# Down weights of a mixture-of-experts loop issued by ScalarE in a queue of its own

## What was changed

The four down transfers of the next item leave SyncE's loop and are issued by ScalarE after `scale_rows`. SyncE's loop issues slots 0 to 7. TensorE no longer frees down slots one by one. ScalarE's loop runs `items - 1` times with the transfers and the last item follows without them. The counts of `gu_done` and `gated` get an offset of 2.

```diff
             with sp.Fori(1, items) as i:
                 e = sp.value_load(meta_i[0:1, bass.ds(i, 1)], min_val=0, max_val=E - 1)
                 gu = w_gate_up[0, bass.ds(e, 1)].rearrange("e k n -> (e k) n")
-                dn = w_down[0, bass.ds(e, 1)].rearrange("e k n -> (e k) n")
-                for s in range(RING):
+                for s in range(KD):
                     if s == KD - 1:
-                        sp.wait_ge(gu_done, i * 2)
-                    elif s == RING - 1:
-                        sp.wait_ge(down_done, i)
+                        sp.wait_ge(gu_done, i * 2 + 2)
                     else:
-                        sp.wait_ge(slot_used, (i - 1) * (RING - 2) + s + 1 - (s > KD - 1))
-                    sp.dma_start(*slot_copy(s, gu, dn)).then_inc(s_slot[s], 16)
+                        sp.wait_ge(slot_used, (i - 1) * (KD - 1) + s + 1)
+                    sp.dma_start(*slot_copy(s, gu, None)).then_inc(s_slot[s], 16)
...
-            with ae.Fori(0, items) as i:
+            def item(i, more):
...
                 by_class(ae, cls, scale_rows)
+                if more:
+                    e = ae.value_load(meta_i[0:1, bass.ds(i + 1, 1)], min_val=0, max_val=E - 1)
+                    dn = w_down[0, bass.ds(e, 1)].rearrange("e k n -> (e k) n")
+                    for s in range(KD, RING):
+                        ae.dma_start(*slot_copy(s, None, dn)).then_inc(s_slot[s], 16)
+
+            last = items - 1
+            with ae.Fori(0, last) as i:
+                item(i, True)
+            item(last, False)
...
-                    if j % 2 == 1 and j < KF - 1:
-                        ins.then_inc(slot_used, 1)
                     return ins
```

More of the change, by code:

```diff
@@ L415, in split_low, with slot_copy @@
             eng.tensor_tensor(low(n), raw(n), high(n).bitcast(F32), ALU.subtract).then_inc(low_made, 1)
+        def slot_copy(s, gate_up, down):
+            if s < KD:
+                return ring[:, s, :], gate_up[s * P:(s + 1) * P, :]
+            j = 2 * (s - KD)
+            return (ring[:, s, :].rearrange("p (j n) -> p j n", j=2),
+                    down.rearrange("(j p) n -> p j n", p=P)[:, j:j + 2, :])
         @block.sync
@@ L444, in _ @@
                         sp.dma_start(xs[:, t, :], x[0, t * P:(t + 1) * P, :]).then_inc(s_x, 16)
[L446 to L451, removed]
             branches, outs = (y_done, 4 * PAIRS), [chunk_used(CHUNKS - PAIRS + c) for c in range(PAIRS)]
@@ L666, in _ @@
             ae.sem_inc(yrow_ready, 1)
+            ae.sem_inc(gu_done, 2)
+            ae.sem_inc(gated, 2)
             ae.dma_start(g1[:, :], norm1_g[0].rearrange("(k p) -> p k", p=P),
@@ L866, in gates_part @@
                     for h in range(2):
-                        ae.wait_ge(gu_done, 2 * i + h + 1)
+                        ae.wait_ge(gu_done, 2 * i + h + 3)
                         r = 2 if c == 1 and h == 1 else h
                         ae.copy(gu_tok[:, r, :], bank[:, r, :]).then_inc(gu_out_a, 1)
-                        ae.wait_ge(gated, 2 * i + h + 1)
+                        ae.wait_ge(gated, 2 * i + h + 3)
                         ae.activation(sg[:, 4 * h:4 * h + 4, 0:N], gate[:, 4 * h:4 * h + 4, 0:N], ACT.Sigmoid,
@@ L1282, in experts_part @@
                         if cls == 1 and h == 0:
-                            ve.wait_ge(gu_done, 2 * i + 1)
+                            ve.wait_ge(gu_done, 2 * i + 3)
                             ve.tensor_copy(gu_tok[:, 1, :], bank[:, 1, :]).then_inc(gu_out_b, 2)
                         if cls == 2:
-                            ve.wait_ge(gu_done, 2 * i + h + 1)
+                            ve.wait_ge(gu_done, 2 * i + h + 3)
                             ve.tensor_copy(gu_tok[:, 2 + h, :], bank[:, 2 + h, :]).then_inc(gu_out_b, 1)
```

## The program it belongs to

```
def expert_rows(args):
    xblk, e = args
    gu = xblk @ w_gate_up[e] + b_gate_up[e]        # 1024 x 2048, 8 MB an expert
    gate, up = gu[:, :D_EXPERT], gu[:, D_EXPERT:]
    gate = jnp.minimum(gate, SWIGLU_LIMIT)
    up = jnp.clip(up, -SWIGLU_LIMIT, SWIGLU_LIMIT)
    act = (up + 1.0) * (gate * jax.nn.sigmoid(SWIGLU_ALPHA * gate))
    return act @ w_down[e] + b_down[e]             # 1024 x 1024, 4 MB an expert
```

## Where the time went without the edit

| | before |
|---|---|
| median of 3 runs | 1596.39 us |
| the profiled execution's own time | 1600.15 us |
| its span | 1598.1 us |
| mean granted TensorE clock | 0.966 |
| TensorE busy | 1464.5 us (92%) |
| ScalarE busy | 425.3 us (27%) |
| bytes moved | 470.31 MB, mean 294 GB/s |
| SyncE's transfer queue (q1) | 452.58 MB, 72.2% of 16 engines' span |

### Profiler output for the unedited kernel

One profiled execution on the slowest core, in us unless ns is written; L12 is line 12 of the kernel. 1 busy time (PEld: TensorE's weight loads), 2 busy tenths in 40 slices (PEclk: granted clock), 3 DMA queues, 4 the chain that ended last, 5 costly groups with the idle time before them and its releaser, 6 DMA issues.

```text
span 1598.1 us, 29156 instructions
## 1 busy us (share of the span) xinstructions
PE 1464.5 (92%) x10623; PEld 809.3 (51%) x10624; DVE 480.1 (30%) x1236; ACT 425.3 (27%) x664; POOL 308.3 (19%) x196
## 2 busy tenths in 40 slices
PE   5999998999997989988989999999999999879997
PEld 5999886688795333333433343343333434223442
DVE  5396467300224222221222222222222222112221
ACT  4433546322212122121112222222222212112222
POOL 5453164655400201010000000100000000100001
PEclk9999999899995899999999999999999999989999
DMA  6223112222626699999999989999999999999996
GB/s 210 80 79 106 54 54 90 69 92 92 223 75 246 263 351 397 395 406 408 411 394 392 370 336 396 397 401 401 396 407 394 386 390 399 399 399 396 399 393 229
DMA packets 121977, 470.31 MB, mean 294 GB/s; under 512 B 12534, under 2 KB 47874, under 8 KB 89112
## 3 DMA queue, kind: packets, MB, share of 16 engines
q1 hardware_dynamic: 113544, 452.58, 72.2%
q0 software_dynamic: 7360, 17.26, 4.6%
q10 hardware_dynamic: 1040, 0.00, 0.0%
HBM read 458.58 MB, written 17.96 MB: 298 GB/s over the span
## 4 chain that ended last, share of the span: by engine, by line
PE 61%; DMA 22%; DVE 9%; issue 4%; ACT 2%; POOLq 1%; POOL 0%; ACTq 0%; SPq 0%; DVEq 0%
PE bank L1612 20%; DMA ring<-in_w_gate_up 11%; PE bank L1640 10%; PE bank L1319 6%; PE bank L1320 6%; PE bank L1321 6%; DMA y_acc<-work,idx 5%; DMA work<-hf_rows,idx_next 4%; PE bank L1647 4%; PE bank L1625 2%; PE bank L1575 1%; DVE work L1249 1%; PE bank L1581 1%; PE bank L1559 1%; PE bank L1402 1%
## 5 line engine op out<-in xcount | busy, mean ns | idle before, releaser
L1612 PE MATMUL bank<-ring,work 128*32 128x512 f32 (+2 forms) x3968 | 593.9, 603 | 40.3 <-DMA ring<-in_w_gate_up 24.2
L1612 PEld LDWEIGHTS bank<-ring,work 128*32 128x32 f32 (+2 forms) x3968 | 171.9, 119 | 400.5 <-issue 347.7
L1640 PE MATMUL bank<-ring,work 128*32 128x256 f32 (+1 forms) x2160 | 166.2, 455 | 8.0 <-DVE work L1269 8.0
L869 ACT COPY work<-bank 128x512 f32<-128x512 f32 x64 | 37.5, 586 | 489.0 <-PE bank L1612 489.0
L1647 PE MATMUL bank<-ring,work 128*64 128x512 f32 (+1 forms) x544 | 137.8, 613 | 0.0
L1234 DVE COPY sc<-sc 128x2 f32<-128x2 f32 x32 | 5.4, 169 | 432.7 <-POOLq L635 432.7
L1640 PEld LDWEIGHTS bank<-ring,work 128*32 128x32 f32 x2160 | 89.3, 110 | 80.8 <-issue 25.5
L1319 PE MATMUL bank<-buf_s,h_high 128*128 128x256 f32 x384 | 111.8, 291 | 5.2 <-ACT ring L692 2.6
L1321 PE MATMUL bank<-buf_s,h_low 128*128 128x256 f32 x384 | 109.3, 285 | 0.0
L1320 PE MATMUL bank<-buf_s,h_high 128*128 128x256 f32 x384 | 109.2, 284 | 0.0
L626 POOL DMA_INDIRECT y_acc<-work,idx x16 | 23.4, 1460 | 413.3 <-issue 413.3
(11 more groups left out here) (294 smaller groups left out, 1974.2 us busy)
## 6 DMA issues: line engine op xcount, KB each, us to landing
ring<-in_w_gate_up SPq DMA_DIRECT2D x256, 1024.0 KB, 18.7
ring<-in_w_down SPq DMA_DIRECT2D x128, 1024.0 KB, 19.6
ring<-in_w_in SPq DMA_DIRECT2D x23, 1024.0 KB, 5.1
work<-in_x SPq DMA_DIRECT2D x8, 512.0 KB, 6.3
ring<-in_w_out SPq DMA_DIRECT2D x4, 1024.0 KB, 4.9
ring<-in_w_branch_b SPq DMA_DIRECT2D x4, 768.0 KB, 4.2
ring<-in_w_branch_a SPq DMA_DIRECT2D x4, 768.0 KB, 4.2
hf_rows<-work SPq DMA_DIRECT2D x4, 512.0 KB, 9.9
```

What stands on the lines that cost most here:

```text
L869: ae.copy(gu_tok[:, r, :], bank[:, r, :]).then_inc(gu_out_a, 1)
L1612: ins = pe.matmul(bank[rows, b, :], xgT[:, k, slots], ring[:, k, cols * BW:(cols + 1) * BW], start=(k == 0), stop=(k == KD - 1))
L1640: ins = pe.matmul(y_bank[c * QW:(c + 1) * QW, to:to + n], act[:, j, tile * QW:(tile + 1) * QW], ring[:, s, at + col:at + col + n], start=( ...
```

## Forecast, written ahead of the run

The prediction took weight transfers, share 0.99 at 384 GB/s, to bound the expert stage. It added 1 us in each of 31 items to 1596 us: 1596 + 31 = 1627 us, range 1588 to 1685.

## Measured

The edit cost 5.7% of the run time.

The changed kernel takes 1689.76 us, the median of 4 runs (1683.82 to 1694.65), against 1597.95 us for the kernel before in the same comparison. The ratio is 1.0566, 95% interval 1.0529 to 1.0603: 92 us slower. The profiled execution has a span of 1682.1 us, 84.0 more than before, at a mean granted TensorE clock of 0.953 (0.966 before).

A forecast was written before the change was run, and what follows sets the result against it.

The forecast's parts named there:

- They share by packets, down gets a third: Down and gate/up queues: turns by packet, gate/up rows 8 KB, down rows 4 KB, so down gets a third.
- Both queues are empty until the next item frees a slot: Item's end: last down slot lands with next item's last gate/up slot, TensorE waits; 2 to 3 us without transfers.
- I take less than half of that, 1 us in each of 31 items: Expert stage: of the 2 to 3 us without transfers an item, only 1 us was charged, 31 items.
- The average item of 33.1 us: Expert stage, 700 to 1560 us: 26 items of 64, 96 and 128 rows in 860 us, 33.1 us each.
- TensorE's own need in a 64-row item: 64-row items: products of 14.6 and 7.8 us, with transposes and activation chain about 28 us.
- There is enough, if the two queues share by bytes: Item's tail: gate/up queue holds 8 MB, about 21 us, against 17.7 us after the last gate/up use.
- The forecast's way to the other side: 64-row items: gate/up waits of 22.7 us vanish, no longer queued behind down weights, giving 1573 us; faster by over 0.3%: 0.15.

## Afterwards

### Why the kernel became slower, and where the prediction failed

The prediction said 1627 us (1588 to 1685), slower with a chance of 0.65. The kernel took 1689.76 us against 1597.95 us before: the side was right, the loss of 92 us was three times the forecast, and the time lay above the range.

**The main cause is the second queue, not the later issue.** With the down weights issued just as late, but by SyncE in its one queue, the kernel took 1612.98 us, 15 over before, so 77 of the 92 us went with the second queue. One queue delivers 12 MB an item in the order of need, at full rate for whatever is due next. Two queues split the engines between what is due now (the down weights of this item) and what is due an item later (gate/up of the next). The Trainium skill, "DMA: Bandwidth & Descriptors", section "Issuing engines are not separate DMA queues", says that transfers of all issuing engines end on the same 16 engines and that several issuers save only the sequencer's time. The trace agrees as to the engines: their share was 1.00 in 1008 to 1023 us with both queues at work, and 0.99 in 900 to 1100 us before; there was nothing to gain, and the order was lost.

**"They share by packets, down gets a third" was right.** In 18 us there were 566 packets of gate/up and 597 of down, 4.20 and 2.31 MB. The last down slot landed 26.6 and 33.3 us after its issue in a pair of 64-row items. With 8 KB down packets, in otherwise the same kernel, the shares were 2.38 and 2.31 MB and the time fell to 1649.33 us; the same packets are worth 4 us in the kernel before.

**"Both queues are empty until the next item frees a slot" was right too.** The transfers' share was 0.33 and 0.36 in 5 us before and behind such a pair. Over the 1103 us of the expert stage it was 94.2%, against 100.3% before: 64 us without transfers, 2.1 us for each of 31 items, inside the 2 to 3 us that the prediction named. In the kernel with one queue and the late issue it was 99.6%.

**The step that failed is the size: "I take less than half of that, 1 us in each of 31 items".** It cut a priced mechanism of 2 to 3 us to less than half, and gave no row for doing so. Taken in full, 31 times 2 to 3 us is 62 to 93 us, or 1658 to 1689 us. Measured was 92 / 31 = 3.0 us an item: in the profiled execution 64 of the 84 us are time without transfers, and for most of the other 20 the engines were busy longer for the same bytes.

The loss did not fall evenly: the 14 items of 96 rows changed by 0.4 us in all, 8 items of 64 rows behind wider ones by 18.0, and 8 behind another 64-row item by 65.6, or 8.2 each. The average item of 33.1 us, with which the prediction worked, gives the sum but not the place. At the 384 GB/s of the kernel before, the twelve slots of an item take about 33 us (an estimate). A 96-row item takes 37 us, so the weights get ahead in it, and the 64-row items behind live on that stock and take 24.9 to 34.6 us, 28.8 in the mean. (The prediction put TensorE's own need in a 64-row item at about 28 us; the shortest item took 24.9.) The changed kernel can keep no down weights ahead: all four slots are still empty when an item starts. A 64-row item behind another one then took 32.2 to 41.0 us. That the smaller stock is why the loss falls on these items is the reading of these times; no run varied the stock alone.

**"There is enough, if the two queues share by bytes" failed as well.** With equal bytes (8 KB down packets) the kernel was still 51 us over before, and its transfers still ran dry for 41 us. The count also left out the third queue. The adds and gathers of rows are a chain through every item; beside two weight queues an add landed in 11.28 us and the gather behind it in 10.70, beside one in 8.92 and 8.70, all with 8 KB down packets. With these packets and the adds left out, the cost of two queues in the 8 items behind a wider one fell from 21.2 to 3.2 us, while in the 8 behind a 64-row item it stayed (27.1 with the adds, 37.1 without).

**The late issue** alone cost 15 us, and issuing three of the four down slots early, still in ScalarE's queue, left 37 us of loss (1634.99 us). The parts are not additive (52 against 92 us): the second queue cost 37 us where the start was early and 77 where it was late.

**The lower clock came behind the waits.** In 1053 to 1073 us TensorE was busy for 10.18 of 20 us and the mean granted clock was 0.83; it fell from 1.00 to 0.51 behind 5 us with 1.21 us of work. Behind this wait eight records took 3.11 us, behind that of the item before 1.96. In sum the 64-row down product has 14.6 us more busy time (93.4 to 108.0). How much of this adds to the 92 us was not tested, as no run held the clock; with one queue and the same late issue the mean clock was 0.962, against 0.953 in the changed kernel and 0.966 before.

The forecast's way to the other side, that gate/up waits of 22.7 us vanish, did come true by the rows: that group no longer waits for transfers. The wait moved to the down product, 31.2 us, with a lower clock behind it.

What stays open: how the 92 us split between the order of weights and the row chain in the changed kernel itself, with its 4 KB down packets. That was separated only with 8 KB packets. What inside the 15 us of the late issue costs the time was not followed up either.

### What to carry to other kernels

Where transfers saturate the engines and one queue already issues in the order of need, a second queue adds no rate and takes the order away; with unequal packets it also gives the smaller ones fewer bytes. Move a stream to another queue only if its lateness is affordable, and look at its packet size first. Where transfers bound the stage, price a hole in them in full: here 64 us of holes came with 84 us of loss. Then look by kind of item: the loss showed in the short items, which had lived on weights fetched ahead, and not in the long ones.

### What the runs showed of the hardware that was not expected

- The split of two queues follows packets closely: 566 to 597 at 8 and 4 KB (4.20 and 2.31 MB), 320 to 309 at 8 and 8 KB (2.38 and 2.31 MB).
- Indirect transfers in the third queue landed later with two busy hardware queues: the median of the add was 8.9 us in the kernel before and 10.7 in the changed one, that of the gather 7.7 and 9.7 (700 to 1550 us of each).
- Fetching the same down bytes in half as many packets of 8 KB gave 0.4% in the kernel with one queue (ratio 0.9962, 0.9938 to 0.9986).
